# A hybrid decoder layer in float32 on one core: about a dozen steps of a hand-written order trade places

## The chip, the core and the metric

The kernel runs on one core of one Trainium2 chip. The metric is the device time of one execution in microseconds. TensorE (PE) does matmuls and transposes, VectorE (DVE), ScalarE (ACT) and GpSimd (POOL) work on the tiles, and SyncE (SP) issues the large DMAs. Each engine works through its own queue in the order in which the program was written; semaphores are all that joins them.

## What is computed

One inference step of a layer for 1024 prompt tokens and 8 x 4 sample tokens. Four attention heads with two score maps each and four recurrent heads (HGRN2) stand side by side, then an output projection and a gated MLP. Cut to what matters here:

```python
aq, ak, av, rq, rf, ri, rg = project(rms_norm(x))          # one projection, 28 column chunks
s = q @ k.T * A_HD ** -0.5 + bias ; p = softmax(mask(s))   # per head, two maps
o_att = (p[0] - lam * p[1]) @ v                            # prompt: blocks of 128 queries; sample: paged cache
f = lb + (1 - lb) * sigmoid(rf); b = cumsum(log f); kk = 1 - f
o = tril(q kk exp(b_t - b_s)) @ v + (q * exp(b)) @ S       # per chunk
S = exp(b_last) * S + (kk * exp(b_last - b)).T @ v
o = rms_norm(o) * silu(rg)
x = x + [rms_norm(o_att) || o] @ w_out
x = x + (silu(conv3(h @ w_gate)) * (h @ w_up)) @ w_down    # h = rms_norm(x)
```

## The kernel before

There are two program blocks. `tail` (the output projection and the MLP, from about 654 us on) isn't touched. `trunk` does the projections, attention and recurrence. After the first units of head 0 every engine runs, for h = 0, 1, 2, `attention(h)` and `recurrence(h)`, then `attention(3)` and `last_recurrence(3)`. Each engine has a function of each of these names that lists its steps by hand. The order of the work is those lists and nothing else.

TensorE's largest pieces are the `unit`s (L143 to L145, 24 matmuls of 128x352): one of the seven projections (Q, K, V, F, G, RQ, RI) for a third of the tokens. Between them stand small steps. They wait for other engines, and the units are what fills the time meanwhile. In `last_recurrence` there is no projection left; the sample tokens' attention over the paged cache takes the units' place.

Attention of a head, for query blocks i = 0 to 7: `scores(h, i)` on TensorE writes both maps into `S` (L686), and needs `e_ready` of block i-1. `maxima(h, i)` on VectorE adds the bias, takes maxima and ends with `farb` (L1455 to L1460). `exponentials(h, i)` on ScalarE (L1127, L1128) starts on that and ends with `e_ready`. `combine(h, i)` on VectorE (L1467 to L1479) joins the maps into `A`. `turn` and `turn_rest` on TensorE (L660) transpose `A` into the banks `TA` (tiles 0 to 3) and `TB` (the others), `turned` and `turned_rest` on ScalarE (L1134, L1139) copy them out, `values(h, i)` (L705) multiplies with V into `TB`, and `attended(h, i)` on ScalarE (L1145) takes that out. `TA` and `TB` are one bank each: each use waits until the one before is copied out (`ta_free`, `tb_free`).

Among this stand the recurrence's preparations: `forget`, `decays` (the scans, L1490), `key_decays` (L1498: the difference to the chunk's last decay, which ScalarE's L1271 exponentiates) and `decayed_queries` (L1503, with ScalarE's exponential L1265 of the decays as input).

The recurrence: GpSimd's `distances(h, l)` (L579, L580) and ScalarE's `level(h, l)` (L1210, an exponential) prepare level l = 1 to 7, VectorE's `weigh(h, l)` (L1515, L1516) multiplies, TensorE's `level(h, l)` (L732, L737) writes a bank `rec`, and VectorE's `level(h, l)` (L1533, a predicated copy) takes it into `AT`. `level_zero` (TensorE L720, VectorE L1523) is the diagonal; VectorE's one waits for `at_clear`, GpSimd's memset of `AT` (L607), and that one for the transposes of block 7. The two banks `rec` go round by a fixed table of uses, so a step waits until the use before it on the same bank is emptied: `state_updates` (L756) for VectorE's level 2, `outputs` (L787, L788) for ScalarE's logarithms of `attention_inverse` (L1160), which follow TensorE's `attention_squares` (L796). `sums` (L655) are the squares' sums of the next head's Q and K, read by ScalarE's `log` (L1115).

The last recurrence adds, for eight sequences j: `turn_keys(j)` (TensorE L813, transposes of cached keys into `z_ps`), `keys(j)` on VectorE (L1669) and ScalarE (L1191), half each, `sample_scores(j)` for two sequences (L826, L830), `sample_maxima`, `sample_exponentials` and `sample_weights` (L1673 to L1675, L1195, L1679 to L1681) for two groups of four sequences, `turn_weights` (L837 to L839), `turned_weights` (L1685, L1686), `sample_values` (L845, L849), `sample_attended` (L1690), `turn_outputs` (L855) and `join_maps` (L1696, L1700). `turn_keys(j)` waits until both halves `keys(j-1)` are copied; `turn_weights(g)` waits for `sample_weights(g)`:

```python
def turn_weights(g):
    pe.wait_ge(p_ready, g + 1)
    for f in range(2):
        pe.wait_ge(ktr_free[f], NB)
```

Of the kernel before, what the change touches and what calls it, by code (L numbers as in the profile page):

```python
# [239 lines left out]
def trunk(nc, io, keep, room, at):  # L240
# [6 lines left out]
    with ExitStack() as ctx:  # L247
# [168 lines left out]
        with nc.Block() as block:  # L416
# [214 lines left out]
            def _(pe):  # L631
# [226 lines left out]
                def attention(h):  # L858
# [13 lines left out]
                    v_part("v0", 0, 4), v_part("v1", 4, 8)  # L872
                    if h:
                        outputs(h - 1)
                    if h:
                        unit(h, F_POS, 0)
# [40 lines left out]
                def recurrence(h):  # L917
                    g = h + 1
# [15 lines left out]
                    unit(g, K_POS, 1)  # L934
                    level(h, 2)
                    sums(g, 0, 2)
# [17 lines left out]
                def last_recurrence(h):  # L954
# [16 lines left out]
                    sample_levels(h)  # L971
                    sample_scores(2)
                    state_updates(h)
# [11 lines left out]
                    turn_weights(0)  # L985
                    level(h, 7)
                    sample_values(0)
                    turn_weights(1)
                    sample_updates(h)
                    attention_squares(h)  # L990
                    sample_values(1)
# [86 lines left out]
            def _(act):  # L1078
# [133 lines left out]
                def attention(h):  # L1212
# [8 lines left out]
                    def rq(n):  # L1221
                        evict(h, RQ_POS, n, RQ).then_inc(z_free, 1)
# [37 lines left out]
                    rq(2)  # L1260
                    attended(h, 3)
                    exponentials(h, 5)
                    ri(0), turned(h, 4), turned_rest(h, 4)
                    act.wait_ge(b_ready, h + 1)
                    a(S1, B, ACT.Exp).then_inc(eb_ready, 1)  # L1265
                    if h + 1 < H:
                        high(chunk_of(h + 1, Q_POS))
                    attended(h, 4)
# [38 lines left out]
                def last_recurrence(h):  # L1307
                    turned(h, 7), attended(h, 6)
                    keys(0), level(h, 1)
                    turned_rest(h, 7)  # L1310
                    keys(1), level(h, 2)
                    attended(h, 7)
                    keys(2), level(h, 3)
                    keys(3), level(h, 4)
                    keys(4), keys(5), sample_exponentials(0), level(h, 5)
                    keys(6), keys(7)
                    sample_outputs(h)
                    level(h, 6), level(h, 7)
                    sample_exponentials(1)
                    attention_square(h)  # L1320
                    output_weights(0), output_weights(1)
                    attention_inverse(h)
                    output_square(h)
                    output_weights(2)
# [94 lines left out]
            def _(dve):  # L1419
# [72 lines left out]

                def key_decays(h):
                    dve.wait_ge(b_ready, h + 1)
                    dve.wait_ge(rg_ready, h + 1)
                    for first, n, w in ((0, NT, P), (T, NB, TS)):
                        view = B[:, first:first + n * w].rearrange("p (n w) -> p n w", w=w)
                        last = v.tensor_tensor(S2[:, first:first + n * w].rearrange("p (n w) -> p n w", w=w), view[:, :, w - 1:w].broadcast_to([P, n, w]), view, ALU.subtract)  # L1498
                    last.then_inc(dk_ready, 1)
# [94 lines left out]
                def attention(h):  # L1594
# [26 lines left out]
                    key_decays(h)  # L1621
# [80 lines left out]
                def last_recurrence(h):  # L1702
                    keys(0)
                    from_a(h, "kd2", KDT, 8, 9)
                    keys(1)
                    spread_queries()
                    level_zero(h)
                    weigh(h, 1)
# [22 lines left out]
                    weigh(h, 6)  # L1731
                    weigh(h, 7)
                    sample_maxima(1)
                    level(h, 6)
                    turned_weights(0)
                    sample_weights(1)
                    level(h, 7)
                    turned_weights(1)
# [879 lines left out]
```

## Time and profile before

| what | us |
|---|---|
| median of 3 runs (1530.28, 1531.35, 1538.9) | 1531.35 |
| the profiled execution | 1531.35 |
| its span, first to last instruction | 1529.6 |
| busy in the span: TensorE | 1485.6 |
| VectorE, ScalarE, GpSimd | 934.8, 496.1, 500.9 |

The mean granted clock of TensorE is 0.984. A row of a timeline gives the start, the time that it took, engine, line, operation, what is written and read, the count of instructions merged in it, and in brackets the engine's idle time ahead of it with what ended that. Times are from the span's start. "S", "TA", "TB" and "z_ps" are PSUM banks; "room" is the one large SBUF tile in which most others lie.

### The profile page before, as it was taken

What the parts mean: (1) busy time and instruction counts of PE and PEld (TensorE: products, weight loads), DVE (VectorE), ACT (ScalarE), POOL (GpSimd) and SP (SyncE); (2) the same over time, 40 slices, a digit from 0 to 9 for tenths busy, and PEclk for the clock granted to TensorE, in tenths of its full rate; (3) what the DMA queues carried; (4) which work ended last, traced back from release to release, by engine and by line L of the source; (5) the groups of instructions that cost most, each with busy time, mean ns of one, the idle gap of its engine ahead of it and who ended that gap; (6) DMA issues with size and microseconds to landing.
All of it is one profiled execution on the core that took longest, in us unless ns stands there. A gap on an engine that the chain in (4) does not pass through costs nothing.

```text
span 1529.6 us, 24431 instructions
## 1 busy us (share of the span) xinstructions
PE 1485.6 (97%) x9601; PEld 1411.0 (92%) x9601; DVE 934.8 (61%) x1524; ACT 496.1 (32%) x992; POOL 500.9 (33%) x234
## 2 busy tenths in 40 slices
PE   7999999999999998999999999999999999999998
PEld 5987989898889887689999999999999999999998
DVE  6448545655664477675666657475756666574755
ACT  6537455646644564363411101010101011010111
POOL 0011412240132013230363617263452616272520
PEclk8999999999999999999999999999999999999999
DMA  8211103102201115453021011021101011120102
GB/s 279 89 56 42 28 17 102 52 15 72 70 28 30 57 43 167 142 167 114 1 84 56 28 56 53 31 75 33 58 28 56 28 56 31 52 69 26 57 0 114
DMA packets 124591, 97.90 MB, mean 64 GB/s; under 512 B 4615, under 2 KB 114572, under 8 KB 124524
## 3 DMA queue, kind: packets, MB, share of 16 engines
q1 hardware_dynamic: 123566, 96.72, 20.3%
q8 instruction: 45, 0.74, 0.2%
q10 hardware_dynamic: 958, 0.26, 0.1%
q14 instruction: 22, 0.18, 0.0%
HBM read 77.45 MB, written 19.52 MB: 63 GB/s over the span
## 4 chain that ended last, share of the span: by engine, by line
PE 57%; issue 0%; ACT 0%; DVE 0%; ACTq 0%; DVEq 0%
PE f_gp L143 6%; PE f_up L143 6%; PE f_gp L145 5%; PE f_dn L2164 5%; PE f_gp L144 5%; PE f_up L144 5%; PE f_up L145 5%; PE f_dn L2166 5%; PE f_dn L2165 5%; PE f_up L2066 2%; PE f_up L2067 2%; PE f_up L2068 2%; PE f_gp L2195 0%; PE f_up L2195 0%; PE f_gp L2099 0%; PE f_dn L2133 0%
## 5 line engine op out<-in xcount | busy, mean ns | idle before, releaser
L135 POOL TENSOR_TENSOR m_hi<-m_raw,ones 128x1024 fp32r<-128x1024 f32 x66 | 163.5, 2478 | 447.1 <-PE f_gp L145 270.6
L2477 DVE TENSOR_TENSOR room<-room,f_dn 128x352 f32<-128x352 f32 x264 | 137.6, 522 | 117.1 <-PE f_dn L2166 117.1
L143 PE MATMUL z_ps<-h_hi,w_hi 128*128 128x352 f32 x600 | 203.2, 339 | 0.0
L145 PE MATMUL z_ps<-h_hi,w_lo 128*128 128x352 f32 x600 | 195.5, 326 | 0.0
L144 PE MATMUL z_ps<-h_lo,w_hi 128*128 128x352 f32 x600 | 195.0, 325 | 0.0
L136 POOL TENSOR_TENSOR m_lo<-m_raw,m_hi 128x1024 fp32r<-128x1024 f32 x66 | 186.0, 2818 | 5.2
L143 PE MATMUL f_gp<-f_hi,m_hi 128*128 128x352 f32 x528 | 172.4, 327 | 0.5 <-DVE room L2356 0.5
L2164 PE MATMUL f_dn<-f_ahi,m_hi 128*128 128x352 f32 x528 | 171.6, 325 | 0.9 <-DVE room L2477 0.9
L143 PE MATMUL f_up<-f_hi,m_hi 128*128 128x352 f32 x528 | 170.3, 323 | 0.0
L2166 PE MATMUL f_dn<-f_ahi,m_lo 128*128 128x352 f32 x528 | 170.0, 322 | 0.0
L2165 PE MATMUL f_dn<-f_alo,m_hi 128*128 128x352 f32 x528 | 170.0, 322 | 0.0
L145 PE MATMUL f_gp<-f_hi,m_lo 128*128 128x352 f32 x528 | 169.6, 321 | 0.0
L144 PE MATMUL f_gp<-f_lo,m_hi 128*128 128x352 f32 x528 | 169.5, 321 | 0.0
L144 PE MATMUL f_up<-f_lo,m_hi 128*128 128x352 f32 x528 | 169.2, 320 | 0.0
L145 PE MATMUL f_up<-f_hi,m_lo 128*128 128x352 f32 x528 | 169.2, 320 | 0.0
L572 POOL TENSOR_TENSOR w_lo<-w_raw,w_hi 128x1024 fp32r<-128x1024 f32 x24 | 57.2, 2385 | 307.0 <-ACT w_hi L1090 307.0
L143 PEld LDWEIGHTS z_ps<-h_hi,w_hi 128*128 128x128 f32 x600 | 115.1, 192 | 1.8 <-issue 1.3
L144 PEld LDWEIGHTS z_ps<-h_lo,w_hi 128*128 128x128 f32 x600 | 115.3, 192 | 0.3
L145 PEld LDWEIGHTS z_ps<-h_hi,w_lo 128*128 128x128 f32 x600 | 114.7, 191 | 0.0
L2311 ACT ACTIVATE f_cp<-f_cp 128x1056 f32<-128x1056 f32 x22 | 23.9, 1088 | 267.5 <-DVE f_cp L2448 267.5
L2164 PEld LDWEIGHTS f_dn<-f_ahi,m_hi 128*128 128x128 f32 x528 | 99.2, 188 | 1.9 <-DVE room L2477 1.2
L143 PEld LDWEIGHTS f_gp<-f_hi,m_hi 128*128 128x128 f32 x528 | 99.1, 188 | 1.1 <-DVE room L2356 0.8
(326 smaller groups left out, 3173.9 us busy)
## 6 DMA issues: line engine op xcount, KB each, us to landing
w_raw<-w_in SPq DMA_DIRECT2D x28, 512.0 KB, 4.0
m_raw<-w_gate SPq DMA_DIRECT2D x22, 512.0 KB, 3.9
m_raw<-w_up SPq DMA_DIRECT2D x22, 512.0 KB, 3.9
m_raw<-w_down SPq DMA_DIRECT2D x22, 512.0 KB, 5.2
room<-x_d SPq DMA_DIRECT2D x3, 1408.0 KB, 7.7
room<-x_prompt SPq DMA_DIRECT2D x8, 512.0 KB, 7.2
s_kp<-cache_k SPq DMA_DIRECT2D x16, 256.0 KB, 3.1
m_raw<-w_out SPq DMA_DIRECT2D x8, 512.0 KB, 5.3
```

The source lines that it names most:

```text
L135: link(nc.gpsimd.tensor_tensor(hi, raw, ones.rearrange("p (o c) -> p o c", o=1).broadcast_to(list(raw.shape)), ALU.mult))
L136: return nc.gpsimd.tensor_tensor(lo, raw, hi.bitcast(F32), ALU.subtract)
L143: nc.tensor.matmul(out, whi[:, k, :], hi[:, k, :], start=(k == 0), stop=False)
L144: nc.tensor.matmul(out, whi[:, k, :], lo[:, k, :], start=False, stop=False)
L145: last = nc.tensor.matmul(out, wlo[:, k, :], hi[:, k, :], start=False, stop=(k == chunks - 1))
L572: tt(wlo[s][:, :, :], raw[s][:, :, :], whi[s][:, :, :].bitcast(F32), ALU.subtract).then_inc(w_ready, 1)
L2066: nc.tensor.matmul(bank, ohi[d][:, k, :], hh[:, k, piece(n)], start=(first and k == chunks[0]), stop=False)
L2067: nc.tensor.matmul(bank, ohi[d][:, k, :], hl[:, k, piece(n)], start=False, stop=False)
L2164: nc.tensor.matmul(out, whi[w][:, d, :], ahi[c][:, piece(n)], start=(c == 0), stop=False)
L2165: nc.tensor.matmul(out, whi[w][:, d, :], alo[c][:, piece(n)], start=False, stop=False)
L2166: last = nc.tensor.matmul(out, wlo[w][:, d, :], ahi[c][:, piece(n)], start=False, stop=(c == G2 - 1))
L2477: v.tensor_tensor(acc[:, d, piece(n)], acc[:, d, piece(n)], dn[b][:, 0:PW], ALU.add).then_inc(dn_free[b], 1)
```

## The change

No instruction is added or removed: steps trade places in the lists of TensorE, ScalarE and VectorE. `key_decays` is no longer a step of its own, it stands at the end of `decays`. The queues of GpSimd and SP stay as they are.

```diff
--- before.py
+++ after.py
@@ -869,9 +869,9 @@
                     if h == 0:
                         unit(h, F_POS, 0)
                     scores(h, 0)
-                    v_part("v0", 0, 4), v_part("v1", 4, 8)
                     if h:
                         outputs(h - 1)
+                    v_part("v0", 0, 4), v_part("v1", 4, 8)
                     if h:
                         unit(h, F_POS, 0)
                     v_part("v2", 8, 9), in_b(h, "k0", K, 0, 4)
@@ -932,8 +932,8 @@
                     in_b(h, "ri1", OR, 4, 8), in_a(h, "ri2", OR, 8, 9)
                     level(h, 1)
                     unit(g, K_POS, 1)
+                    sums(g, 0, 2)
                     level(h, 2)
-                    sums(g, 0, 2)
                     sample_levels(h)
                     state_updates(h)
                     unit(g, K_POS, 2)
@@ -969,8 +969,8 @@
                     turn_keys(3)
                     level(h, 2)
                     sample_levels(h)
+                    state_updates(h)
                     sample_scores(2)
-                    state_updates(h)
                     turn_keys(4)
                     level(h, 3)
                     turn_keys(5)
@@ -982,13 +982,12 @@
                     sample_outputs(h)
                     sample_scores(6)
                     level(h, 6)
-                    turn_weights(0)
+                    turn_weights(0), turn_weights(1)
                     level(h, 7)
                     sample_values(0)
-                    turn_weights(1)
                     sample_updates(h)
+                    sample_values(1)
                     attention_squares(h)
-                    sample_values(1)
                     turn_outputs(0)
                     outputs(h)
                     turn_outputs(1)
@@ -1258,13 +1257,14 @@
                     act.wait_ge(f_ready, h + 1)
                     a(S1, S1, ACT.Ln).then_inc(lf_ready, 1)
                     rq(2)
+                    exponentials(h, 5)
                     attended(h, 3)
-                    exponentials(h, 5)
-                    ri(0), turned(h, 4), turned_rest(h, 4)
                     act.wait_ge(b_ready, h + 1)
                     a(S1, B, ACT.Exp).then_inc(eb_ready, 1)
+                    ri(0)
                     if h + 1 < H:
                         high(chunk_of(h + 1, Q_POS))
+                    turned(h, 4), turned_rest(h, 4)
                     attended(h, 4)
                     exponentials(h, 6)
                     act.wait_ge(dk_ready, h + 1)
@@ -1312,11 +1312,11 @@
                     attended(h, 7)
                     keys(2), level(h, 3)
                     keys(3), level(h, 4)
-                    keys(4), keys(5), sample_exponentials(0), level(h, 5)
-                    keys(6), keys(7)
+                    keys(4), sample_exponentials(0), level(h, 5)
+                    keys(5), keys(6)
                     sample_outputs(h)
-                    level(h, 6), level(h, 7)
-                    sample_exponentials(1)
+                    keys(7), level(h, 6)
+                    sample_exponentials(1), level(h, 7)
                     attention_square(h)
                     output_weights(0), output_weights(1)
                     attention_inverse(h)
@@ -1489,8 +1489,6 @@
                         for t in range(first, first + n * w, w):
                             last = v.tensor_tensor_scan(B[:, t:t + w], keep["ones"][:, 0:w], S1[:, t:t + w], 0.0, ALU.mult, ALU.add)
                     last.then_inc(b_ready, 1)
-
-                def key_decays(h):
                     dve.wait_ge(b_ready, h + 1)
                     dve.wait_ge(rg_ready, h + 1)
                     for first, n, w in ((0, NT, P), (T, NB, TS)):
@@ -1618,7 +1616,6 @@
                     decays(h)
                     combine(h, 5)
                     maxima(h, 6)
-                    key_decays(h)
                     decayed_queries(h)
                     combine(h, 6)
                     decayed_keys(h)
@@ -1700,12 +1697,12 @@
                         v.tensor_tensor(out, out, both[:, i, i, 1], ALU.add)
 
                 def last_recurrence(h):
+                    level_zero(h)
                     keys(0)
+                    weigh(h, 1)
                     from_a(h, "kd2", KDT, 8, 9)
                     keys(1)
                     spread_queries()
-                    level_zero(h)
-                    weigh(h, 1)
                     from_a(h, "ri0", RI, 0, 4)
                     weigh(h, 2)
                     keys(2)
@@ -1729,13 +1726,12 @@
                     level(h, 5)
                     keys(7)
                     weigh(h, 6)
+                    sample_maxima(1)
                     weigh(h, 7)
-                    sample_maxima(1)
+                    sample_weights(1)
                     level(h, 6)
-                    turned_weights(0)
-                    sample_weights(1)
+                    turned_weights(0), turned_weights(1)
                     level(h, 7)
-                    turned_weights(1)
                     sample_attended(0)
                     sample_updates(h)
                     sample_attended(1)
```

In the late part of every head VectorE's queue changes like this (the difference of the two orders, one piece; L1490 are the scans, L1496 and L1498 the same `key_decays` after and before, L1467 and L1469 begin `combine(h, 5)`, L1459 and L1460 end `maxima(h, 6)`):

```order
 L1490 SCALAR_TENSOR_TENSOR room<-ones,room 128x128 x8
 L1490 SCALAR_TENSOR_TENSOR room<-ones,room 128x4 x8
+L1496 TENSOR_TENSOR room<-room 128x1024
+L1496 TENSOR_TENSOR room<-room 128x32
 L1467 TENSOR_TENSOR lt<-ls 128x2
 L1469 RECIPROCAL rl<-lt 128x2
@@ -169,9 +171,7 @@
 L1459 TENSOR_SCALAR negm<-mx 128x2
 L1460 TENSOR_SCALAR farb<-mx,far 128x2
-L1498 TENSOR_TENSOR room<-room 128x1024
-L1498 TENSOR_TENSOR room<-room 128x32
-L1503 TENSOR_TENSOR room<-room 128x1056
```

The two subtractions have moved ahead of `combine(h, 5)` and `maxima(h, 6)`, right behind the scans.

ScalarE's queue there, head 0, before, from `attended(h, 3)` (the first row) on; L1127 and L1128 are `exponentials(h, 5)`, L1098 is `ri(0)`, L1134 and L1139 copy out the turned block 4, L1265 is the exponential of the decays, L1090 the weights' copy:

```order
L1145 ACTIVATE room<-TB 128x128
L1127 ACT_TABLE_LOAD
L1127 ACTIVATE room,ls<-S,farb 128x512
L1128 ACTIVATE room,ls<-room,negm 128x256
L1127 ACTIVATE room,ls<-S,farb 128x512
L1128 ACTIVATE room,ls<-room,negm 128x256
L1098 ACTIVATE room<-z_ps 128x352
L1134 ACTIVATE room<-TA 128x512
L1139 ACTIVATE room<-TB 128x128
L1265 ACTIVATE room<-room 128x1056
L1090 ACTIVATE w_hi_70<-w_raw_67 128x1024
```

And after (lines are lower by one or two):

```order
L1126 ACT_TABLE_LOAD
L1126 ACTIVATE room,ls<-S,farb 128x512
L1127 ACTIVATE room,ls<-room,negm 128x256
L1126 ACTIVATE room,ls<-S,farb 128x512
L1127 ACTIVATE room,ls<-room,negm 128x256
L1144 ACTIVATE room<-TB 128x128
L1263 ACTIVATE room<-room 128x1056
L1097 ACTIVATE room<-z_ps 128x352
L1089 ACTIVATE w_hi_70<-w_raw_67 128x1024
L1133 ACTIVATE room<-TA 128x512
L1138 ACTIVATE room<-TB 128x128
```

`attended(h, 3)` has gone behind the exponentials, and the two copies of the turned block 4 behind the exponential of the decays, `ri(0)` and the weights' copy.

VectorE at the start of the last recurrence, before (L1669 is `keys`, L1431 a copy out of `TA`, L1660 to L1663 `spread_queries`, L1523 `level_zero`, L1515 and L1516 `weigh`):

```order
L1669 COPY s_KT_80<-z_ps 128x4x128
L1431 COPY room<-TA 32x128
L1669 COPY s_KT_81<-z_ps 128x4x128
L1660 COPY s_QZ<-QS 64x8x4 x8
L1662 TENSOR_SCALAR sfac<-rowsel,lam 128x1
L1663 TENSOR_TENSOR sfac<-sfac,rowsel 128x1
L1523 COPY_PREDICATED room<-lmask,S 128x512 x2
L1515 TENSOR_TENSOR room<-room 128x528
L1516 TENSOR_TENSOR room<-room 128x528
```

And after:

```order
L1521 COPY_PREDICATED room<-lmask,S 128x512 x2
L1666 COPY s_KT_80<-z_ps 128x4x128
L1513 TENSOR_TENSOR room<-room 128x528
L1514 TENSOR_TENSOR room<-room 128x528
L1431 COPY room<-TA 32x128
L1666 COPY s_KT_81<-z_ps 128x4x128
L1657 COPY s_QZ<-QS 64x8x4 x8
L1659 TENSOR_SCALAR sfac<-rowsel,lam 128x1
L1660 TENSOR_TENSOR sfac<-sfac,rowsel 128x1
```

`level_zero` has gone ahead of `keys(0)`, and `weigh(h, 1)` ahead of the copy of the last key tile and `keys(1)`.

## Rows read from the trace of the kernel before

**Rows 1.** Windows: stretch, busy us of the engines, granted clock, DMA share, GB/s

```profile
340.00:510.00 170.00, 165.56 (x1121) 149.12 (x1120) 92.09 (x188) 93.08 (x172) 37.50 (x24) 0.96 0.15 45
585.00:596.00 11.00, 8.21 (x49) 7.96 (x47) 3.08 (x6) 2.60 (x8) 6.37 (x6) 0.69 0.78 222
620.00:640.00 20.00, 19.41 (x194) 13.11 (x192) 11.17 (x25) 8.04 (x13) 2.05 (x1) 0.83 0.50 153
```

**Rows 2.** TensorE's waits over the span: waited for, us in total, times, longest

```profile
PE S L686 <- ACT room L1128: 8.9, 12, 1.2
...
PE TA L660 <- DVE room L1479: 2.8, 1, 2.8
```

**Rows 3.** Timeline of VectorE, head 0, late attention: start, us, what, [idle before]

```profile
139.06 0.22 DVE L1460 TENSOR_SCALAR farb<-mx,far 128x2 f32<-128x2 f32 x1
139.20 1.32 DVE L1498 TENSOR_TENSOR room<-room 128x1024 f32<-128x1024 f32 x2
```

**Rows 4.** Timeline of ScalarE, the same stretch

```profile
130.81 0.69 ACT L1127 ACTIVATE room<-S,farb 128x512 f32<-128x512 f32 x1 [0.23 <-DVE farb L1460]
...
135.09 1.07 ACT L1090 ACTIVATE w_hi<-w_raw 128x1024 fp32r<-128x1024 f32 x1
...
139.32 0.80 ACT L1127 ACTIVATE room<-S,farb 128x640 f32<-128x640 f32 x1 [2.62 <-DVE farb L1460]
```

**Rows 5.** Timeline of TensorE, the same stretch

```profile
135.00 1.38 PE L705 MATMUL TB<-room 128*128 128x128 f32 x10
...
142.01 1.99 PE L686 MATMUL S<-room 64*128 64x512 f32 x8 [1.15 <-ACT room L1128]
```

**Rows 6.** Timeline of ScalarE and TensorE, start of attention of head 1

```profile
217.16 1.28 ACT L1160 ACT_TABLE_LOAD   x1 [4.21 <-PE S L796]
...
218.40 0.42 PEld L660 LDWEIGHTS TA<-ident,room 128*128 128x128 f32 x4
...
218.45 1.27 ACT L1160 ACTIVATE room<-S,eps 128x512 f32<-128x512 f32 x2
...
219.33 0.41 PE L787 MATMUL S<-room 128*128 128x128 f32 x2
```

**Rows 7.** Timeline of TensorE, recurrence of head 0

```profile
182.76 0.81 PE L655 MATMUL S<-room,blk 128*128 128x352 f32 x2
...
184.40 2.02 PE L756 MATMUL S<-room 128*128 128x128 f32 x16 [0.53 <-DVE room L1533]
```

**Rows 8.** Timeline of VectorE, TensorE and GpSimd, start of the last recurrence

```profile
595.40 0.69 DVE L1669 COPY s_KT<-z_ps 128x512 f32<-128x512 f32 x1 [7.43 <-PE z_ps L813]
...
596.24 1.06 PE L813 MATMUL z_ps<-ident,s_kp 128*128 128x128 f32 x8
...
596.47 0.96 POOL L607 MEMSET room<- 128x1024 f32 x1 [1.99 <-PE TB L660]
...
597.51 3.20 DVE L1660 COPY s_QZ<-QS 64x32 f32<-64x32 f32 x8
...
601.19 1.36 DVE L1523 COPY_PREDICATED room<-lmask,S 128x512 f32<-128x512 int32 x2
```

**Rows 9.** TensorE's waits from 587 to 655 us, the last recurrence

```profile
PE S L732 <- DVE room L1516: 0.9, 1, 0.9
PE TA L660 <- DVE room L1431: 0.8, 1, 0.8
```

**Rows 10.** Timeline, end of the last recurrence

```profile
630.60 0.20 ACT L1279 ACTIVATE room<-S 128x32 f32<-128x32 f32 x1 [1.61 <-PE S L766]
...
634.19 0.45 DVE L1673 TENSOR_TENSOR s_sc<-S,sbias 128x288 f32<-128x288 f32 x1
...
636.77 0.37 DVE L1681 TENSOR_SCALAR s_sc<-s_sc,sfac 128x288 f32<-128x288 f32 x1
...
642.43 2.07 PE L796 MATMUL S<-room,ones 128*128 128x512 f32 x4 [0.48 <-DVE room L1571]
...
653.50 0.42 DVE L1700 TENSOR_TENSOR OS<-OS,z_ps 128x16 f32<-128x16 f32 x4
```

## The prediction

> **What bounds the kernel now.** I read the windows of stretches first, then TensorE's waits, then the timelines of the engines around those waits. The profiled execution took 1531.35 us, which is also the median of the three runs; its span is 1529.6 us, so 1.75 us lie around it and I add differences to 1531.35. From 340 to 510 us TensorE is busy 165.56 of 170 us [rows 1]: it is the bound, and another engine's delay costs time only where it reaches TensorE's queue. All edits lie in the first program block, up to about 654 us. TensorE's waits there are few and short: 12 waits for ScalarE's exponentials, none above 1.2 us, make 8.9 us, and a single one of 2.8 us is for VectorE [rows 2]. So little can be won, and each bit of cover that the new order takes away is lost time. The second thing to see is the granted clock: 0.69 over 11 us behind that 2.8 us wait, 0.83 over 620 to 640 us and 0.96 over 340 to 510 us [rows 1]. That is 3.4 us (11 x 0.31), 3.4 us and 6.8 us of full clock lost, in stretches at 1.2 instead of 2.4 GHz.
>
> **Part A, late attention, four heads.** `key_decays` (two instructions, 1.32 us) stands behind `maxima(h, 6)` now. There it is free: `farb` of block 6 comes at 139.06, ScalarE takes up `exponentials(6)` at 139.32 after a 2.62 us wait for it, and while it works VectorE does the decays from 139.20 and the decayed queries, all done before the exponentials are [rows 3, 4]. So VectorE, then ScalarE, then TensorE is one chain here: `scores(7)` waits 1.15 us at 142.01 for exactly those exponentials [rows 5]. The change puts the 1.32 us behind the scans, ahead of `combine(h, 5)` and `maxima(h, 6)`, where VectorE has no idle time. Everything that follows starts 1.3 us later, and the place left behind turns into an idle 1.3 us under `exponentials(6)`. Queued behind it is all of VectorE; ScalarE waits for `farb`, and TensorE for ScalarE with `scores(7)` and all behind it.
> The edits of ScalarE give nothing back. `attended(3)` leaves the place ahead of `exponentials(5)`, but those wait 0.23 us for `farb` at 130.81 anyway [rows 4]. Now it comes at 133.2, and TensorE's `turn_rest(4)` needs the bank that it frees, so `scores(6)` slips 0.3 us. `turned(4)`, which ScalarE does right behind `ri(0)` now, goes behind the weight copy that ends at 135.09 + 1.07 = 136.16 [rows 4], so with its rest it is done about 137.1, and `values(4)` starts there instead of at 135.00 [rows 5]: 2.1 us late. TensorE then comes to `scores(7)` 2.1 us later and finds 1.15 of them already in its old wait: 1.0 us net, less than the 1.3 us by which the exponentials are late. The later decides: +1.3 us a head. Below, `values(5)`, `combine(6)` and `maxima(7)` hang on the same two events and slip with them, so nothing is caught up. 4 x 1.3 = **5.2 us**. Bounds: 4 x 0 if TensorE had slack I don't see, 4 x 2.1 if all of the wait at `values(4)` came on top of what follows; no gain, since the 0.23 us wait for `farb` stands ahead of every copy that ScalarE puts off.
>
> **Part B, start of attention, heads 1 to 3.** `outputs(h-1)` now comes ahead of the eight transposes of V. It needs the bank that ScalarE's first logarithm of `attention_inverse` frees. ScalarE loads its table at 217.16 and runs two logarithms from 218.45 in 1.27 us, so the first ends about 219.1. TensorE has its transposes from 218.40 and starts `outputs` just at 219.33 [rows 6]: they cover that wait exactly. Moved behind, they leave TensorE idle from 218.40 to 219.1. VectorE's first copy of V stays behind `output_gate`, so nobody gets anything sooner. 3 x 0.7 = **2.1 us** (0 to 3 x 0.93, the length of the cover).
> The row shows that a switch of tables costs 1.28 us: the logarithm starts at 218.45, 0.01 us behind the load's end [rows 6]. The Trainium skill (ScalarE: Activation LUTs, What ACT_TABLE_LOAD costs) charges a drain of about 1.38 us besides the load, 2.66 us in all. By that rule this term would be 3 x 2.1 us; the trace does not agree, since no such time follows the load.
>
> **Part C, recurrence, heads 0 to 2.** The third `sums` (two matmuls from 182.76, 0.81 us, some 0.75 without the overlap into the next) goes ahead of level 2 [rows 7]. `state_updates` waits 0.53 us at 184.40 until VectorE has emptied the bank of level 2 [rows 7], and that copy now starts 0.75 us later. The `sums` filled this very wait. ScalarE's third logarithm gets its input earlier, but its table load and `scale` have no one waiting. 3 x 0.75 = **2.2 us** (0 to 3 x 0.81).
>
> **Part D, last recurrence.** Four steps and the end.
> VectorE now begins with `level_zero`, which needs the cleared `AT`. GpSimd clears it only once TensorE has turned the last tile: 596.47 + 0.96 = 597.43. Behind it are queued `keys(0)`, `weigh(1)`, the `kd2` copy, `keys(1)` and the eight copies of queries, and TensorE's `turn_keys(1)` waits for `keys(0)`. That was ready at once and starts at 596.24; now 597.4 + 1.36 + 0.69 = 599.5 [rows 8], 3.3 us later. `sample_scores(0)` waits for the query copies: 599.5 + 1.3 + 0.3 + 0.7 + 3.2 = 605.0, about 4 us late, of which 0.78 come back because the wait of 0.8 us ahead of `ri2` goes [rows 8, 9]. Net +3.2.
> `state_updates` ahead of `sample_scores(2)` uncovers VectorE's copy of level 2, a wait of some 1.6 us; TensorE then arrives later at three waits for VectorE behind it, the longest 0.9 us [rows 9], which vanish. Net +0.3 (0 to 1.6).
> `keys(7)` of ScalarE goes behind `sample_outputs`, which waits 1.61 us for TensorE [rows 10]. `sample_scores(6)`, next on TensorE, needs both keys halves: 0.2 + 0.6 + hand-over, +0.85.
> `turn_weights(1)` is put ahead of level 7. It waits for `sample_weights(1)`, whose chain from `sample_maxima(1)` took from 634.19 to 636.77 + 0.37 = 2.95 us [rows 10]; now `level(7)` of ScalarE (1.0) and `weigh(7)` (1.36) stand in it, 5.3 us with hand-overs. Under it TensorE has level 6 and `turn_weights(0)`, 1.65 us. A wait of about 3.4 us, for one of 0.33 that goes: +3.0.
> At the end the squares come behind `sample_values(1)` (2.9 us), which no longer hides ScalarE's table load and logarithm. Their start slips by those 2.9 less the 0.5 us that they wait now. From their start to VectorE's last join it is 11.5 us, 642.43 to 653.50 + 0.42 [rows 10]; with `sample_values(1)` out of it I count 9.8. 2.4 - 1.7: +0.7.
> Sum 3.2 + 0.3 + 0.85 + 3.0 + 0.7 = **8.0 us**. At least the first step, 3 us; at most every step without what comes back, 3.3 + 1.6 + 0.85 + 3.4 + 2.4, 12 us.
>
> **Clock.** Two new waits above 3 us stand in the last recurrence. After the wait of 2.8 us the clock was at 1.2 GHz and 3.4 us were lost [rows 1, 2]. For two such stretches 0 to 6.8 us; later waits swallow part, I take **3 us**. The Trainium skill (TensorE: Matmul & The Clock Gate, Part 1) puts the cost of throttled time at half of it and calls its place variable from run to run; the rows agree on the half.
>
> A + B + C + D + clock = 5.2 + 2.1 + 2.2 + 8.0 + 3 = 20.5 us, 1531.35 + 20.5 = **1552 us**, 1.3% slower. The queues of SP and GpSimd keep their order, and ScalarE loads as many tables as before.
>
> **Rivals.** *The waits shrink as the order means them to.* The early `level_zero`, early logarithms and paired `turn_weights` remove TensorE's waits of the last recurrence, the two of [rows 9] and six below 0.6 us, some 3.5 us, with nothing new: 1528 us, no slower. It decides if `AT` is clear by 595.4, when the first keys arrive; GpSimd's row at 596.47 speaks against it [rows 8]. Chance 0.06.
> *The clock comes back.* Everything moves by microseconds, and the slow stretches of 340 to 510 us (6.8) and 620 to 640 (3.4) fall elsewhere or nowhere; for it, no wait above 1.2 us stands ahead of most of them [rows 2], so a small shift may decide. With 17.5 from A to D, none of the 3, and 8.5 of those 10.2 returned: 1540 us, +0.6%, not slower as far as this can be measured. It decides above 2.2 us returned. Against it: more waits mean more cause for a low clock. 0.24.
> *The clock loses more.* The new wait of some 1.7 us at `values(4)` costs a stretch in each head too, 1.7 us each, and both of D cost in full: 17.5 + 6.8 + 4 to 7 = 1560 us. 0.18.
> *The forecast*, 1547 to 1558 us: 0.52.
>
> About 1% (15.3 us) is what a measurement of this kernel tells from no change. Slower by more: 0.52 + 0.18 = 0.70. Within: 0.24 + 0.05 = 0.29. Faster by more: 0.01. The range 1540 to 1563 leaves out the first rival and the edges; the bounds of the terms, all low or all high at once, give +3 and +32 us.
>
> **What would show it.** `scores(7)` waiting again about 0.4 us, but 1.3 us later after the scans, and a new wait at `values(4)` near 1.7 us for ScalarE; one of 0.7 us for ScalarE at `outputs`; 1.2 us at `state_updates`; `turn_keys(1)` waiting 3.2 us and `turn_weights(1)` 3.4 us for VectorE; block end near 671 us instead of 654. I am wrong if `exponentials(6)` are no later after the scans, or if `keys(0)` is copied before 597 us (in times of before).

## The result and the profile after

The changed kernel took 1558.82 us, median of 4 runs (1551.75 to 1563.51), against 1530.82 of the kernel before beside it: a ratio of 1.0178, 95% interval 1.0152 to 1.0204. The profiled execution took 1558.37 us with a span of 1556.6 us, 27.0 us more than the profiled one of before. Line numbers of the changed kernel are up to four lower than before's.

The windows come first, from 60 us to the start of the next program block, in each kernel (stretch; its length; busy us and count for TensorE, its weight loads, VectorE, ScalarE, GpSimd; granted clock; DMA share; GB/s). Of before:

```profile
60.00:654.23 594.23, 567.44 (x3891) 506.18 (x3890) 346.29 (x739) 311.98 (x614) 137.82 (x91) 0.97 0.20 60
...
588.02:654.23 66.21, 60.35 (x526) 47.06 (x527) 42.86 (x103) 24.45 (x37) 21.88 (x17) 0.90 0.57 170
```

Of after, the same two stretches, and the one of [rows 1] between them:

```profile
60.00:681.15 621.15, 573.29 (x3888) 509.49 (x3887) 348.97 (x736) 310.92 (x613) 137.31 (x91) 0.96 0.19 58
...
340.00:510.00 170.00, 161.15 (x1103) 146.60 (x1103) 92.52 (x180) 88.17 (x168) 39.47 (x26) 0.97 0.15 45
...
601.66:681.15 79.49, 65.15 (x526) 49.81 (x527) 41.36 (x103) 24.20 (x37) 20.78 (x17) 0.83 0.46 142
```

The first block became 26.92 us longer (621.15 - 594.23) and everything behind it takes what it took, 1556.6 - 681.15 = 875.4 us against 1529.6 - 654.23 = 875.4. TensorE does the same work in both, so the 5.85 us more of busy time (573.29 - 567.44) go with its lower clock (0.96 for 0.97), and the other 21.1 us are idle time: new waits. Half of the loss lies in the last recurrence, 79.49 against 66.21 us: +13.3, of which 4.8 are busy time and 8.5 idle. From 340 to 510 us the clock is as it was (0.97 against 0.96), but TensorE is busy 4.4 us less.

TensorE's waits over the span (waited for: us in total, times, longest), against [rows 2]:

```profile
PE S L686 <- ACT room L1127: 9.5, 8, 2.7
...
PE TB L705 <- ACT room L1138: 6.0, 7, 1.6
PE S L756 <- DVE room L1531: 5.3, 4, 1.8
...
PE z_ps L813 <- DVE s_KT L1666: 4.0, 1, 4.0
PE z_ps L837 <- DVE s_sc L1678: 3.9, 1, 3.9
PE TB L660 <- ACT room L1144: 3.1, 4, 0.8
...
PE S L787 <- ACT room L1159: 2.5, 3, 0.9
```

Every row is a wait at a place that the prediction named, but the first has another size than forecast. Four of its eight waits are the old ones of 0.6 us at `scores(5)`, the others are `scores(7)`: 0.46 us in head 0, as forecast, but 2.65 in heads 1 and 2, and 1.40 in head 3, where no weights' copy makes `values(4)` late. Timelines of TensorE there (start, us, what, [idle before]):

```profile
142.44 1.99 PE L686 MATMUL S<-room 64*128 64x512 f32 x8 [0.46 <-ACT room L1127]
...
282.73 1.35 PE L705 MATMUL TB<-room 128*128 128x128 f32 x10 [1.59 <-ACT room L1138]
...
291.21 1.56 PE L686 MATMUL S<-room 64*128 64x512 f32 x6 [2.65 <-ACT room L1127]
```

What the exponentials wait for is VectorE, and on it the last instruction of `combine(h, 5)`, L1479. VectorE and GpSimd in head 0 and in head 1:

```profile
135.39 1.02 DVE L1479 SCALAR_TENSOR_TENSOR room<-room,c 128x768 f32<-128x768 f32 x1
135.44 3.21 POOL L572 TENSOR_TENSOR w_lo<-w_raw,w_hi 128x1024 fp32r<-128x1024 f32 x1 [13.25 <-ACT w_hi L1089]
...
281.96 3.21 DVE L1479 SCALAR_TENSOR_TENSOR room<-room,c 128x768 f32<-128x768 f32 x1
282.01 2.35 POOL L572 TENSOR_TENSOR w_lo<-w_raw,w_hi 128x1024 fp32r<-128x1024 f32 x1 [13.25 <-ACT w_hi L1089]
```

The same instruction takes 1.02 us in head 0 and 3.21 in head 1 (and 2), beside GpSimd's split of the next head's Q weights. In each pair one takes its own time and the other ends behind it by nearly its own: L1479 by 0.81 us (285.17 - 284.36), the split by 2.24 (138.65 - 136.41). The same two rows of before, head 0:

```profile
134.96 1.02 DVE L1479 SCALAR_TENSOR_TENSOR room<-room,c 128x768 f32<-128x768 f32 x1
...
136.24 2.41 POOL L572 TENSOR_TENSOR w_lo<-w_raw,w_hi 128x1024 fp32r<-128x1024 f32 x1 [13.13 <-ACT w_hi L1090]
```

There L1479 ended at 135.98 and the split began at 136.24, so they never met. Counted from the start of `scores(5)` (125.76 in before, 124.83 in after), L1479 now starts 1.36 us later and the split 0.13: moving `key_decays` pushed L1479 onto it. Head 3, with no next head, has no split and 1.02 us. From the start of `scores(5)` to that of `scores(7)` TensorE takes 17.6 us in heads 0 and 3 and 19.8 in heads 1 and 2, against 16.25 in every head of before: 2 x 1.36 + 2 x 3.56 = 9.8 us for part A.

Start of the last recurrence, VectorE, TensorE and GpSimd, against [rows 8]:

```profile
608.06 0.95 POOL L607 MEMSET room<- 128x1024 f32 x1
609.05 1.33 DVE L1521 COPY_PREDICATED room<-lmask,S 128x512 f32<-128x512 int32 x2 [7.44 <-POOL room L607]
610.28 0.67 DVE L1666 COPY s_KT<-z_ps 128x512 f32<-128x512 f32 x1
...
611.10 1.94 PE L813 MATMUL z_ps<-ident,s_kp 128*128 128x128 f32 x8 [4.01 <-DVE s_KT L1666]
...
613.02 1.49 DVE L1657 COPY s_QZ<-QS 64x32 f32<-64x32 f32 x8
```

VectorE waits 7.44 us for GpSimd's clearing, and the first keys' copy, which was ready, stands behind it. One row moved the other way: the eight copies of queries take 1.49 us instead of 3.20 [rows 8].

Its end, against [rows 10]:

```profile
647.81 3.57 PE L826 MATMUL S<-s_KT,s_QZ 128*32 128x256 f32 x16 [0.87 <-ACT s_KT L1190]
...
652.84 0.53 ACT L1194 ACTIVATE s_sc<-s_sc,snm 128x288 f32<-128x288 f32 x1 [4.23 <-DVE snm L1672]
653.37 1.04 ACT L1209 ACTIVATE room<-room 128x1024 f32<-128x1024 f32 x1
...
656.04 0.37 DVE L1678 TENSOR_SCALAR s_sc<-s_sc,sfac 128x288 f32<-128x288 f32 x1
...
656.47 0.47 PE L837 MATMUL z_ps<-ident,s_sc 128*128 128x128 f32 x1 [3.87 <-DVE s_sc L1678]
```

The first row is `sample_scores(6)` waiting for ScalarE's keys. The others are the chain of `sample_weights(1)`: ScalarE's exponential, its level 7, VectorE's last multiplication, and TensorE waits 3.87 us for it.

### The profile page after: what moved, and what is told of

It is laid out like the page before. It is cut to its first block, busy times and chain, and to the rows that moved or that the text cites. A ratio compares the mean times of both kernels' runs of the same rounds, so it can differ in the third digit from the quotient of the medians.

```text
span 1556.6 us, 24432 instructions
## 1 busy us (share of the span) xinstructions
PE 1490.5 (96%) x9601; PEld 1413.2 (91%) x9601; DVE 935.2 (60%) x1524; ACT 495.8 (32%) x992; POOL 499.7 (32%) x234
## 4 chain that ended last, share of the span: by engine, by line
PE 56%; DVE 0%; issue 0%; ACT 0%; ACTq 0%; DVEq 0%
PE f_gp L143 5%; PE f_up L143 5%; PE f_gp L145 5%; PE f_dn L2160 5%; PE f_gp L144 5%; PE f_up L144 5%; PE f_up L145 5%; PE f_dn L2162 5%; PE f_dn L2161 5%; PE f_up L2062 2%; PE f_up L2063 2%; PE f_up L2064 2%; PE f_gp L2191 0%; PE f_up L2191 0%; PE f_gp L2095 0%; PE f_dn L2129 0%
```

## The experiments

Each kernel is built on before, unless it is said otherwise. The questions: is part A the chain of VectorE, GpSimd or ScalarE's order; do the parts add up; and what is the clock's share? The numbers of all runs stand in one table behind them.

**e1, the key decays alone.**

```diff
@@ decays(h): the body of key_decays follows the scans
-                def key_decays(h):
                     dve.wait_ge(b_ready, h + 1)
@@ late attention
-                    key_decays(h)
```

> The kernel before with key_decays alone moved behind the scans. Theory (chain): combine(5), maxima(6) and the exponentials of block 6 start 1.3 us later in every head, so TensorE's wait ahead of scores(7) grows from 1.15 to about 2.5 us in all four heads, alike in heads 0 and 3: +5.2 us, 1536 us. Second theory (GpSimd beside VectorE): where combine(5)'s last instruction (scalar_tensor_tensor of two SBUF tiles, 128x768, 1.02 us) and GpSimd's split of the Q weights overlap and GpSimd was first, that instruction takes 3.2 us instead of 1.0, so in heads 0 to 2 the wait can be 2.2 us longer still (about 4.7 us), never in head 3, which has no such split: up to +11.8 us, 1543 us. Rival (order of ScalarE matters): the wait stays at 1.15 us.

Ratio 1.0114 (1.0093 to 1.0135). `scores(7)` waits 4.6 us in heads 0 to 2 and 2.47 in head 3, so the two waits differ by what GpSimd's split adds. VectorE and GpSimd in head 0, and VectorE in head 3:

```profile
134.86 2.40 POOL L572 TENSOR_TENSOR w_lo<-w_raw,w_hi 128x1024 fp32r<-128x1024 f32 x1 [13.12 <-ACT w_hi L1090]
134.94 3.12 DVE L1479 SCALAR_TENSOR_TENSOR room<-room,c 128x768 f32<-128x768 f32 x1
...
144.10 1.23 PE L686 MATMUL S<-room 64*128 64x512 f32 x2 [4.57 <-ACT room L1128]
...
584.60 1.02 DVE L1479 SCALAR_TENSOR_TENSOR room<-room,c 128x768 f32<-128x768 f32 x1
```

Here the split starts first in all three heads and VectorE is late in all three. The stretch from `scores(6)` to `scores(7)` grows by 3.47 us in heads 0 to 2 and 1.36 in head 3, 11.8 us. In heads 0 to 2 the granted clock is at its lower level around the end of the long wait, which ends at 144.10 us in head 0. Windows there, in heads 0 and 1:

```profile
142.00:149.00 7.00, 4.90 (x14) 2.38 (x15) 5.17 (x11) 4.13 (x12) 0.00 (x0) 0.51 0.01 2
292.00:299.00 7.00, 5.60 (x17) 3.08 (x18) 5.18 (x8) 3.43 (x9) 0.00 (x0) 0.52 0.00 0
```

**e2, ScalarE's late order alone.**

```diff
-                    attended(h, 3)
                     exponentials(h, 5)
-                    ri(0), turned(h, 4), turned_rest(h, 4)
+                    attended(h, 3)
@@ behind eb_ready
+                    ri(0)
                     if h + 1 < H:
                         high(chunk_of(h + 1, Q_POS))
+                    turned(h, 4), turned_rest(h, 4)
```

> The kernel before with ScalarE's order of late attention alone changed. Chain theory: a wait of 0.8 us ahead of turn_rest(4) and one of about 1.6 us ahead of values(4) (0.65 us in head 3) appear, but TensorE finds 1.15 us of them in its old wait ahead of scores(7), so scores(7) comes some 1.0 us later in heads 0 to 2 and some 0.1 in head 3: +3 us, 1534 us. Rival (ScalarE's part is where the head's loss comes from): 1.9 us or more a head, +7 us.

Ratio 0.998 (0.9962 to 0.9998): the waits came and the added time did not. `scores(6)` starts 0.42 us later and `scores(7)` another 0.42 in heads 0 to 2, and the old wait at `scores(7)` is gone. But the block is 6.7 us shorter. The windows show by what:

```profile
340.00:510.00 170.00, 164.53 (x1161) 148.60 (x1160) 93.39 (x190) 95.77 (x179) 37.42 (x24) 1.00 0.15 45
...
60.00:647.49 587.49, 557.47 (x3891) 497.83 (x3891) 346.12 (x739) 311.91 (x614) 137.56 (x91) 0.99 0.21 61
```

The clock is granted in full over all of 340 to 510 us, where before has 0.96 [rows 1]. The 3 us that I expected were there (3.2 of idle time), and TensorE's busy time fell by 10.0.

**e3, the last recurrence alone** (the three `last_recurrence` orders of the change, nothing else).

> The kernel before with the three lists of the last recurrence alone changed. Theory: waits of TensorE of 4 us ahead of turn_keys(1), 1.7 us ahead of state_updates, 0.9 us ahead of sample_scores(6), 3.9 us ahead of turn_weights(1), and slow-clock stretches behind them: the block's end comes 11 to 14 us later, the rest of the kernel as before: 1542 to 1545 us. Rival (the loss there came with the phase in which the heads arrive, not with this order): under 5 us.

Ratio 1.0091 (1.0069 to 1.0113), as expected. The block's end comes 12.0 us later (666.20 - 654.23), nearly half of the change's 26.9: that is part D with its clock.

**e4, the changed kernel with the weight copy last.** GpSimd's split starts when ScalarE's copy of the Q weights is done, so this moves the split away from `combine(h, 5)`.

```diff
-                    if h + 1 < H:
-                        high(chunk_of(h + 1, Q_POS))
                     turned(h, 4), turned_rest(h, 4)
                     attended(h, 4)
+                    if h + 1 < H:
+                        high(chunk_of(h + 1, Q_POS))
```

> The changed kernel, with ScalarE's copy of the next head's Q weights behind attended(4), so that GpSimd's split of them (2.4 us) starts some 3 us later, when combine(5) is done. Contention theory: combine(5)'s scalar_tensor_tensor takes 1.02 us in every head (it took 3.2 in heads 1 and 2), the exponentials of block 6 come 2.2 us earlier in these two: 4.4 us less than the changed kernel, 1554 us, and values(4) waits 0.6 instead of 1.6 us without a gain of its own. Rival (the 3.2 us are no matter of GpSimd): the row stays at 3.2 us in heads 1 and 2 and the time at 1558.

Ratio 1.021 (1.0187 to 1.0233); no gain. L1479 is back at 1.02 us in every head, but the split now meets another instruction. VectorE and GpSimd in head 0:

```profile
139.35 2.40 POOL L572 TENSOR_TENSOR w_lo<-w_raw,w_hi 128x1024 fp32r<-128x1024 f32 x1 [15.73 <-ACT w_hi L1089]
...
139.89 0.69 DVE L1457 TENSOR_REDUCE mx<-room 128x2 f32<-128x512 f32 x1
140.61 1.16 DVE L1458 SCALAR_TENSOR_TENSOR mx<-mx,far 128x2 f32<-128x2 f32 x1
```

L1458 works on two columns and takes 0.22 us elsewhere; here it ends at 141.77, as the split does (141.75). The reduction ahead of it, one input, lay under the split too and took its usual 0.69. So the stretch to `scores(7)` is 10.6 us in heads 0 to 2: 1.26 less than the change in heads 1 and 2, 0.94 more in head 0, together 1.6 us less; TensorE's busy time grew by 5.6 us against the changed kernel and took more than that.

**e5, outputs and sums alone** (parts B and C as in the change).

> The kernel before with parts B and C alone (outputs ahead of the V transposes; third sums ahead of level 2). Theory: 0.8 us more at outputs in heads 1 to 3 and 0.65 us more at state_updates in heads 0 to 2, as the profile of the changed kernel has them, 4.4 us in all: 1533 us against 1528.8 of the kernel before, ratio 1.003, with no change of the clock. Rival: these waits open new stretches at 1.2 GHz, each 3.4 us: 1537 us or more. Rival: the waits are given back by later ones, 1529 us.

Ratio 0.9986 (0.9971 to 1.0000), where 1.003 was expected. The waits at `state_updates` are there, 1.2 us in heads 0 to 2. Of those at `outputs` the first is 0.8 us, the second 0.16 and the third nothing: TensorE's squares ahead of these two took 3.65 and 3.07 us at the lower clock, for 2.07 at the full one, so TensorE arrived when the logarithm was nearly or already done. TensorE idles 3.0 us more and is busy 4.4 us less.

**e6, the changed kernel with the decays put back behind `maxima(h, 6)`.**

> The changed kernel with the key decays put back behind maxima(6). Theory (contention and chain): scores(7) waits no more than 0.5 us in all four heads, combine(5)'s last instruction takes 1.02 us, heads 1 and 2 lose no 2.2 us and the 1.3 us a head goes too, 9.8 us with what it costs of the clock: 1545 to 1549 us, ratio to before 1.010 to 1.013. Rival (ScalarE's order is itself the cost of part A): the time stays at 1555 to 1559 us. Rival (the clock gives back all that waits cost): below 1543 us.

Ratio 1.0104 (1.0088 to 1.0121). `scores(7)` waits 0.04 us at most. The decays are worth 1.0178 - 1.0104 = 0.0074 of the change, 11.3 us by the medians, and 9.1 us by the ends of the block in the two profiles (681.15 - 672.10).

**e7, the queries' copies first in the last recurrence.**

```diff
                 def last_recurrence(h):
+                    spread_queries()
                     keys(0)
                     from_a(h, "kd2", KDT, 8, 9)
                     keys(1)
-                    spread_queries()
```

> The kernel before with the eight copies of the queries put at the head of VectorE's last recurrence, where it waits 7.4 us for TensorE and GpSimd does nothing. Contention theory: the eight copies take 1.5 us instead of 3.2, level_zero comes at about 598.3 instead of 601.2, the wait of 0.78 us of TensorE ahead of the ri copies goes; 1 to 2 us faster, 1527 us against 1528.8, ratio 0.999, or up to 5 us where a stretch at 1.2 GHz goes too. Rival (the copies are slow by themselves): 3.2 us again, but hidden all the same, same time. Rival: the keys' copies wait behind them and turn_keys(1) comes late, slower by 1 us.

Ratio 0.9991 (0.9980 to 1.0002), and my reading of the place was wrong. GpSimd is not idle there; as soon as `combine` is done it starts on distances, and the timelines of VectorE and GpSimd read:

```profile
590.83 6.64 DVE L1660 COPY s_QZ<-QS 64x32 f32<-64x32 f32 x8
...
591.06 1.07 POOL L579 TENSOR_TENSOR room<-room 128x528 f32<-128x528 f32 x1 [3.63 <-DVE room L1479]
592.09 1.07 POOL L580 TENSOR_TENSOR room<-room 128x528 f32<-128x528 f32 x1
593.11 1.07 POOL L579 TENSOR_TENSOR room<-room 128x528 f32<-128x528 f32 x1
```

The eight copies take 6.64 us, where 1.5 was expected and before has 3.20. A copy of 64x32 elements now lasts about as long as one of GpSimd's instructions.

**e8, only the start of the last recurrence** (`level_zero(h)`, `keys(0)`, `weigh(h, 1)`, then as before).

> The kernel before with only the start of VectorE's last recurrence changed: level_zero, keys(0), weigh(1), then the rest. Theory: turn_keys(1) waits 3.5 to 4 us for VectorE, behind GpSimd's clearing; the copies of queries run beside nothing of GpSimd and take 1.5 us instead of 3.2, so that later waits shrink by 1 to 2 us; net +3 us and 0 to 3.4 us of clock, 1532 to 1535 us against 1528.8. Rival: level_zero is not held by GpSimd and nothing waits: 1528 us.

Ratio 1.0003 (0.9989 to 1.0018), less than expected. `turn_keys(1)` waits 3.2 us, and the block holds 3.3 us more idle time, as the prediction's step has it; busy time is 1.2 us less.

**e9, the paired `turn_weights` alone**, with what ScalarE and VectorE do for it.

```diff
-                    turn_weights(0)
+                    turn_weights(0), turn_weights(1)
                     level(h, 7)
                     sample_values(0)
-                    turn_weights(1)
@@ ScalarE
-                    level(h, 6), level(h, 7)
-                    sample_exponentials(1)
+                    level(h, 6)
+                    sample_exponentials(1), level(h, 7)
```

> The kernel before with the paired turn_weights alone, on TensorE, VectorE and ScalarE (sample_exponentials(1) ahead of level(7), sample_weights(1) ahead of level(6) of VectorE). Theory: TensorE waits 3.4 to 3.9 us at turn_weights(1), against 0.33 before, and nothing behind it gives that back: +3 to +3.5 us, and 1.7 to 3.4 us of clock behind the wait: 1536 to 1538 us against 1531.9, ratio 1.003 to 1.004. Together with e8 (1.0003) it should leave a good half of e3's 1.009 to the other edits and to the clock. Rival: this pair is the whole of part D, 1543 us or more. Rival: as with e8 the clock returns what the wait costs, 1532 us.

Ratio 1.0054 (1.0034 to 1.0074), more than expected. The wait is 3.17 us and idle time grows by 2.8, as worked out; busy time grows by 6.8. TensorE's wait and the window behind it:

```profile
640.36 0.33 PE L837 MATMUL z_ps<-ident,s_sc 128*128 128x128 f32 x1 [3.17 <-DVE s_sc L1680]
...
638.00:655.00 17.00, 14.15 (x59) 6.38 (x59) 7.13 (x20) 5.78 (x8) 4.67 (x2) 0.70 0.11 31
```

**e10, the squares behind `sample_values(1)` alone.**

> The kernel before with only attention_squares behind sample_values(1). Theory: TensorE's 0.48 us wait for VectorE at the squares goes, but outputs(h) then waits for the table load and logarithm that sample_values(1) covered, 0.9 us, and the block ends 0.7 us later: 1532.5 us, ratio 1.0005, the same within the measurement. Rival: the squares are what the last part hangs on, 2.4 us or more, 1534.5 us.

Ratio 1.0001 (0.9983 to 1.0019): 0.7 us of idle time, as expected.

**e11, a candidate:** ScalarE's order (e2), outputs and sums (e5) and the queries' copies first (e7) in one.

> A candidate: the kernel before with ScalarE's late order (e2), outputs and sums as in the change (e5) and the queries' copies first (e7), without the early decays and without the new last recurrence. Theory (each of these left the clock higher than it cost in waits, 0.998, 0.9986 and 0.9991, and they do not touch one another): ratio 0.996 to 0.997, 1525 to 1526.5 us. Rival (the clock's places are drawn anew for each program, the three small gains do not add): 0.998 to 1.001, 1528.5 to 1533 us. Rival (the waits add, about 7 us, and the clock does not answer): 1539 us.

Ratio 1.0005 (0.9991 to 1.0020). The three small gains do not add: the busy time falls by 3.3 us only, where e2 alone had 10.0. The idle time grows by 4.1 us, for 7.3 that the three have by themselves (6.0 with e12 in e2's place).

**e12, the kernel of e2 again.**

> The kernel of e2 (ScalarE's late order alone) a second time. If its low share of 1.2 GHz (10.2 us of the first block against 34.1 of the kernel before) belongs to the program, the ratio is again 0.997 to 0.999 and the profile again shows fewer than four such stretches from 60 us to the block's end. If it was the draw of one profile or one chip, the ratio is 1.000 or, with the waits of 0.8 us in each head coming through, up to 1.002, and the stretches number six to eight as in the kernel before.

Ratio 0.995 (0.9932 to 0.9969), 1524.15 us: the gain comes again. Before itself moved between the two measurements, from 1528.75 to 1531.48 us, so the two ratios differ although e2 and e12 took the same time. The windows from 340 to 510 us are as in e2, clock 1.00, and from 60 us to the block's end only three stretches are at the lower level. This kernel is faster than before and after.

**The sums.** TensorE's busy time from 60 us to the end of the first block, and the idle time in the same window (its length less the busy time), each as the difference to before's 567.44 and 26.79 us, one profile of each kernel:

| kernel | ratio | idle, us | busy, us |
|---|---|---|---|
| after | 1.0178 | +21.1 | +5.9 |
| e1 decays | 1.0114 | +10.4 | +2.6 |
| e2 / e12 ScalarE's order | 0.998 / 0.995 | +3.2 / +1.9 | -10.0 / -8.8 |
| e3 last recurrence | 1.0091 | +7.8 | +4.2 |
| e4 after, weights last | 1.021 | +18.3 | +11.5 |
| e5 outputs, sums | 0.9986 | +3.0 | -4.4 |
| e6 after, decays back | 1.0104 | +13.3 | +4.6 |
| e7 queries first | 0.9991 | +1.0 | -0.2 |
| e8 level_zero first | 1.0003 | +3.3 | -1.2 |
| e9 weights pair | 1.0054 | +2.8 | +6.8 |
| e10 squares last | 1.0001 | +0.7 | -1.2 |
| e11 candidate | 1.0005 | +4.1 | -3.3 |

The idle column is good to some 1.4 us, by the two rows of one kernel. It adds: e2 + e3 + e5 = 14.0 for 13.3 in e6, and with e1 24.4 for 21.1 in after, where e1's wait can swallow part of those of e2, which no run here separates. Only e11 lies clearly below its sum. The busy column does not: e2 + e3 + e5 = -10.2 for +4.6 in e6. A small entry of it says little by itself: the runs of before beside the experiments, one kernel, have granted clocks from 0.980 to 0.990 and took 1525.4 to 1539.0 us.

## Why the prediction was right or wrong

The side and the places were right, the size was short: 27.0 us in the profiled executions where 20.5 were forecast. In idle time and clock apart, 17.5 + 3 were forecast and 21.1 + 5.9 found. The 1558.8 us lie at the upper edge of the 1547 to 1558 that the prediction called its forecast, and near its rival "the clock loses more" (1560). That rival's mechanism is not what came: it wants 11 to 14 us from the clock, and 5.9 were found. That the total comes near it is chance, most of the difference being part A's idle time.

**Part A was mis-sized**, 5.2 us forecast, 9.8 found. The chain was right: head 0 has +1.36 us for 1.3, the waits of 0.46 at `scores(7)` and 1.59 at `values(4)` stand where 0.4 and 1.7 were named, and e6, where `scores(7)` waits no longer, shows that the decays carry it. The step that failed is "Everything that follows starts 1.3 us later": it moved VectorE's instructions as blocks of fixed length and did not ask which GpSimd instruction they would now lie beside. That adds 2.2 us in heads 1 and 2, 4.4 in all, and e1, e4 and head 3 show it from three sides: with the split first in three heads the loss comes three times, with the split moved it moves to another instruction, and without a split it isn't there. The upper bound, 4 x 2.1 = 8.4, was short for the same reason. It could have been seen in before's trace, where L1479 ended 0.26 us ahead of the split's start, but I had read VectorE there without GpSimd beside it. The Trainium skill (SBUF — State Buffer, Who interferes with whom) has VectorE instructions with two SBUF inputs and GpSimd instructions that read SBUF share one port, held by whoever comes first for the whole instruction. By that rule L1479 would run behind the split and end its own 1.02 us after it, at 285.38 as an estimate; the trace agrees within 0.2 us, with 285.17. Of the one-input instructions here, a reduction was not held (e4) and the copies of queries were (e7).

That ScalarE's order alone would cost 1.0 us a head, covered by the decays' 1.3, holds: e2 has 0.84 in heads 0 to 2. Taken alone this order costs no time at all, since the busy time fell.

**Part B** was forecast at 3 x 0.7 = 2.1 us; head 1 waits 0.82, head 2 0.81 and head 3 nothing, 1.6 us in all. The new row of head 1 has the table load at 219.21, the logarithm at 220.50:

```profile
219.21 1.28 ACT L1159 ACT_TABLE_LOAD   x1 [4.21 <-PE S L796]
...
220.50 1.26 ACT L1159 ACTIVATE room<-S,eps 128x512 f32<-128x512 f32 x2
...
221.34 0.46 PE L787 MATMUL S<-room 128*128 128x128 f32 x2 [0.82 <-ACT room L1159]
```

The load is again followed at once by the logarithm, so the rival size of 2.1 us did not come. In head 3 TensorE ran at the lower clock (0.52 from 518 to 520 us), the squares ahead took 3.04 us instead of 2.07, and `outputs` began without a wait: the prediction had taken the full clock in all three heads. **Part C**: 0.75 forecast; the wait at `state_updates` is 1.19 us for 0.53, so +0.66. Together B and C are 1.6 + 3 x 0.66 = 3.6 us, for 4.3.

**Part D**: 8.0 us forecast. TensorE's waits there grow from 3.6 to 11.9 us, by 8.3, the one of 2.8 us that both have left out: 4.0 at `turn_keys(1)` (3.2 forecast), 1.8 at `state_updates` (1.6), 0.48 and 0.87 at `sample_scores` (0.85 in one), 3.87 at `turn_weights(1)` (3.4), 0.91 at `outputs`. e8, e9 and e10 give 3.3, 2.8 and 0.7 of idle time for the terms 3.2, 3.0 and 0.7. The 0.8 us more at `turn_keys(1)` are GpSimd's. In before it stood idle for 1.99 us ahead of the clearing [rows 8]; in after the clearing follows directly on its distances:

```profile
601.75 1.07 POOL L579 TENSOR_TENSOR room<-room 128x528 f32<-128x528 f32 x1 [3.63 <-DVE room L1479]
...
606.85 1.27 POOL L580 TENSOR_TENSOR room<-room 128x512 f32<-128x512 f32 x1
```

These six instructions take 6.4 us from the last attention's end in both. TensorE ran at its lower level there in before (0.55 on the mean of the stretch) and reached the keys 6.7 us behind the start of its last turn (594.76 - 588.02); in after the clock was 1.00 and it took 3.9 (605.51 - 601.66). In e3, e4, e6 and e8, where TensorE was slowed there too, GpSimd's clearing waited for TensorE by 0.4 to 2.0 us and `turn_keys(1)` for 3.16 each time. What the full clock gives in this place, GpSimd takes.

A to D are 9.8 + 3.6 + 8.3 = 21.7 us by the waits, for 21.1 us of idle time.

**The clock was mis-sized**, 3 us forecast, 5.9 found, 4.8 of them in the last part. e9 shows how much hangs on one wait of 3 us, 6.8 us of busy time where I allowed 1.7 to 3.4. The rival in which it comes back was a real one: e2 has it by 10.0 us, and again in e12 by 8.8; e5 has 4.4. Why the full set of changes does not keep it, and why e2 keeps the full clock over two heads, stays open; each run shows where the clock was low, none what a shift of one us would make of it.

## What to carry to other kernels

When an instruction moves by a microsecond, look at what the neighbour engines do at its new place, GpSimd above all, and not only at its own queue; here two-input instructions and small copies of VectorE were held, a reduction was not. Keep waits and clock in separate columns, idle and busy time of the bounding engine over the same work: the first adds up here within 1 to 3 us, the second does not, and one order of ScalarE that adds 2 to 3 us of waits is the fastest of all, by 0.2 to 0.5% of before. When the instruction at the head of a queue waits for another engine, as `level_zero` does, all that is ready behind it waits too.

## What was unexpected of the hardware

- VectorE and GpSimd: L1479 takes 1.02 us alone, 3.12 to 3.21 beside GpSimd's 2.35 to 2.40 us split; where L1479 keeps its 1.02, the split takes 3.21. Starts that the profile puts 0.05 us apart (VectorE ahead in both heads) do not tell which of them is held up.
- A small VectorE instruction is held as well: one on two columns went from 0.22 to 1.16 us, and 64x32 copies, with one input, from 0.18 to as much as 1.2 us.
- The mean granted clock goes with the program, though not to the last run: the kernel of e2 and e12 has 0.991 to 0.994 in 14 of its 15 runs and 0.986 in one, and before has 0.980 to 0.990. Kernels that differ by 2 to 3 us of waiting differ by 9 to 10 us of TensorE's busy time.
